# Cross-attention heads placed between chunks of the query and output projections

### What is the reference?

```python
hq = rms_norm(x, xattn_norm_g[l])
q = (hq @ w_q[l]).reshape(b, s, XA_HEADS, XA_HEAD_DIM)      # 4 heads of 256
kv = mem_n @ w_kv[l]
k, v = jnp.split(kv, 2, axis=-1)
...
sc = jnp.einsum("bshd,bmhd->bhsm", q, k).astype(jnp.float32) * xa_scale
pr = jax.nn.softmax(sc, axis=-1).astype(v.dtype)
att = jnp.einsum("bhsm,bmhd->bshd", pr, v).reshape(b, s, d)
x = x + att @ w_o[l]
...
hf = rms_norm(x, ffn_norm_g[l])
```

### What was edited?

The query projection's first half (s = 0) is computed in full. Its second half is split into pieces of four, two and two chunks, and each piece is placed between the scores of a head in the first half and the rest of that head. The output projection's first half is split likewise between the heads of the second half. `scores` and `heads` are the two parts of what was one loop body; `residual_items` makes the output projection's items without running them, and `run_items` runs some items of one half. The last head of the first half and the first of the second half are run as a pair, both scores first.

```diff
@@ -628,6 +628,15 @@
                     evac(s, ps)
                     tick()
 
+        def run_items(items, s):
+            for blk, ncol, col0, rhs, evac in items:
+                nk = len(rhs)
+                ps = P.next()
+                for kc in range(nk):
+                    MM(ps.v(), blk.v(kc * ncol + col0, kc * ncol + col0 + 128), sub(rhs[kc], s), kc == 0, kc == nk - 1)
+                evac(s, ps)
+                tick()
+
         def norm_stats_fin(s, pn):
             rs = RSB.v(s * ST, (s + 1) * ST)
             rstd_from(rs, pn[s].v())
@@ -645,7 +654,7 @@
                     reads=o.keys, dma_sem="out%d_%d" % (c, s))
                 out_tokens.append(tok)
 
-        def residual_stage(items_wo_evac, kind, gbase, apply_rate=1):
+        def residual_items(items_wo_evac, kind, gbase, apply_rate=1):
             pn = [P.take(), P.take()]
             last = kind == "final"
             lag_apply = (2, 4) if last else (0, 0)
@@ -670,8 +679,10 @@
                             defer(lambda c=c: norm_apply(s, c, kind, gbase, b, hf), 4 + lag_apply[s] + c // rate, 2 if last else s)
                 return ev
 
-            items = [(blk, ncol, col0, rhs, mk(oc)) for oc, (blk, ncol, col0, rhs) in enumerate(items_wo_evac)]
-            proj_group(items, True)
+            return [(blk, ncol, col0, rhs, mk(oc)) for oc, (blk, ncol, col0, rhs) in enumerate(items_wo_evac)]
+
+        def residual_stage(items_wo_evac, kind, gbase):
+            proj_group(residual_items(items_wo_evac, kind, gbase), True)
 
         def mem_load(b):
             for i_ in range(2):
@@ -939,33 +950,53 @@
                         ACT(VV[mc].v(jb * 512, (jb + 1) * 512), ps.v(), AF.Copy)
                         tick()
             wqb = [ring_get(l, "wq0"), ring_get(l, "wq1")]
-            proj_group([(wqb[qc // 4], 512, (qc % 4) * 128, H,
-                         (lambda s, ps, qc=qc: ACT(sub(Q[qc], s), ps.v(), AF.Identity, scale=1.0 / 16))) for qc in range(8)], True)
-            ri = 0
-            for hd in range(4):
-                for s in range(2):
-                    E = []
+            qi = [(wqb[qc // 4], 512, (qc % 4) * 128, H,
+                   (lambda s, ps, qc=qc: ACT(sub(Q[qc], s), ps.v(), AF.Identity, scale=1.0 / 16))) for qc in range(8)]
+            expd = {}
+
+            def scores(hd, s):
+                expd[hd, s] = []
+                for mc in range(2):
+                    ps = P.next()
+                    for dc in range(2):
+                        MM(ps.v(), KT[2 * hd + dc].v(mc * 128, (mc + 1) * 128), sub(Q[2 * hd + dc], s), dc == 0, dc == 1)
+                    e = EBR.next()
+                    ACT(e.v(), ps.v(), AF.Exp)
+                    expd[hd, s].append(e)
+
+            def heads(hd, s):
+                E = expd.pop((hd, s))
+                psd = P.next()
+                for mc in range(2):
+                    MM(psd.v(), ONES1.v(), E[mc].v(), mc == 0, mc == 1)
+                rd = F[(2 * hd + s) % 4]
+                ACT(rd.v(0, ST), psd.v(), AF.Ln)
+                ACT(rd.v(0, ST), rd.v(0, ST), AF.Exp, scale=-1.0)
+                for dc in range(2):
+                    pso = P.next()
                     for mc in range(2):
-                        ps = P.next()
-                        for dc in range(2):
-                            MM(ps.v(), KT[2 * hd + dc].v(mc * 128, (mc + 1) * 128), sub(Q[2 * hd + dc], s), dc == 0, dc == 1)
-                        e = EBR.next()
-                        ACT(e.v(), ps.v(), AF.Exp)
-                        E.append(e)
-                    psd = P.next()
-                    for mc in range(2):
-                        MM(psd.v(), ONES1.v(), E[mc].v(), mc == 0, mc == 1)
-                    rd = F[ri % 4]
-                    ri += 1
-                    ACT(rd.v(0, ST), psd.v(), AF.Ln)
-                    ACT(rd.v(0, ST), rd.v(0, ST), AF.Exp, scale=-1.0)
-                    for dc in range(2):
-                        pso = P.next()
-                        for mc in range(2):
-                            MM(pso.v(), VV[mc].v(hd * 256 + dc * 128, hd * 256 + (dc + 1) * 128), E[mc].v(), mc == 0, mc == 1)
-                        TT("dve", sub(ATT[2 * hd + dc], s), pso.v(), rd.v(0, ST), ALU.mult)
+                        MM(pso.v(), VV[mc].v(hd * 256 + dc * 128, hd * 256 + (dc + 1) * 128), E[mc].v(), mc == 0, mc == 1)
+                    TT("dve", sub(ATT[2 * hd + dc], s), pso.v(), rd.v(0, ST), ALU.mult)
+
+            flush_tag((0,))
+            run_items(qi, 0)
+            flush()
+            for hd in range(3):
+                scores(hd, 0)
+                run_items(qi[4:6] if hd == 1 else qi[6:8] if hd == 2 else qi[0:4], 1)
+                heads(hd, 0)
+            scores(3, 0)
+            scores(0, 1)
+            heads(3, 0)
+            heads(0, 1)
             wab = [ring_get(l, "woa0"), ring_get(l, "woa1")]
-            residual_stage([(wab[oc // 4], 512, (oc % 4) * 128, ATT) for oc in range(8)], "H", LB + 72, apply_rate=4)
+            oi = residual_items([(wab[oc // 4], 512, (oc % 4) * 128, ATT) for oc in range(8)], "H", LB + 72, apply_rate=4)
+            for hd in range(1, 4):
+                scores(hd, 1)
+                run_items(oi[2 * hd - 2:2 * hd], 0)
+                heads(hd, 1)
+            run_items(oi[6:8], 0)
+            run_items(oi, 1)
 
         def ffn(l, hf):
             LB = l * NVL
```

### Where does the old version spend its time?

One profiled execution on the slowest core, in us unless ns is written; L12 is line 12 of the kernel. 1 busy time (PEld: TensorE's weight loads), 2 busy tenths in 40 slices (PEclk: granted clock), 3 DMA queues, 4 the chain that ended last, 5 costly groups with the idle time before them and its releaser, 6 DMA issues.

```text
span 4191.3 us, 56900 instructions; the slowest of 8 cores (4155.9 to 4191.3 us)
## 1 busy us (share of the span) xinstructions
PE 3937.4 (94%) x18320; PEld 1797.1 (43%) x18320; DVE 2655.0 (63%) x3240; ACT 1983.3 (47%) x3793; POOL 203.6 (5%) x379
## 2 busy tenths in 40 slices
PE   6999999999999999989999999999999989999898
PEld 2444444444443444434444444444444434444343
DVE  4537775377764876548775387653867549665576
ACT  3445435454454543445444464434645445453544
POOL 1000001000000000000010000100000000000000
PEclk9899999999999999999999999999999999999999
DMA  6552353534752336333574434534257524352242
GB/s 129 111 91 49 67 94 71 91 53 78 145 126 51 66 64 106 66 55 52 101 153 101 85 52 80 94 65 85 51 111 141 105 44 76 67 98 53 53 76 68
DMA packets 108816, 348.20 MB, mean 83 GB/s; under 512 B 11888, under 2 KB 46960, under 8 KB 83952
## 3 DMA queue, kind: packets, MB, share of 16 engines
q0 software_dynamic: 41760, 275.11, 38.3%
q1 hardware_dynamic: 66768, 69.46, 6.2%
HBM read 586.05 MB, written 16.78 MB: 144 GB/s over the span
## 4 chain that ended last, share of the span: by engine, by line
PE 85%; ACT 6%; DVE 4%; issue 3%; DMA 1%; SPq 0%; DVEq 0%; ACTq 0%; POOLq 0%; POOL 0%
PE ps L424 85%; ACT F L397 2%; DVE H L411 2%; ACT AR L397 1%; ACT L397 1%; ACT RS L397 1%; DVE AR L728 1%; ACT SQ L397 1%; DVE X L401 1%; DMA AR<-xT 0%; DVE SQ L401 0%; ACT GB L397 0%; DMA RING<-wst 0%; DVE X L411 0%; DMA AR<-AR 0%
## 5 line engine op out<-in xcount | busy, mean ns | idle before, releaser
L424 PE MATMUL ps<-H,RING 128*128 128x512 bf16 x10240 | 2321.9, 386 | 97.9 <-DVE H L411 47.7
L424 PEld LDWEIGHTS ps<-H,RING 128*128 128x128 bf16 x10240 | 1012.1, 99 | 1366.4 <-issue 249.0
L424 PE MATMUL ps<-AR,RING 128*128 128x512 bf16 x4864 | 1085.1, 380 | 34.1 <-ACT RS L397 21.6
L397 ACT ACTIVATE AR<-ps 128x512 bf16<-128x512 f32 (+1 forms) x1024 | 602.6, 600 | 675.6 <-PE ps L424 648.4
L411 DVE SCALAR_TENSOR_TENSOR F<-AR,VEC,F 128x1024 f32<-128x1024 bf16 (+1 forms) x576 | 687.9, 1194 | 100.9 <-ACT F L397 58.2
L424 PEld LDWEIGHTS ps<-AR,RING 128*128 128x128 bf16 x4864 | 475.1, 98 | 614.9 <-issue 60.6
L401 DVE TENSOR_TENSOR X<-ps,X 128x512 f32<-128x512 f32 x512 | 341.4, 686 | 280.4 <-PE ps L424 280.4
L397 ACT ACTIVATE SQ<-X 128x512 bf16<-128x512 f32 x384 | 241.9, 631 | 575.0 <-DVE X L401 493.0
L397 ACT ACTIVATE GB<-ps 128x512 bf16<-128x512 f32 x320 | 184.0, 606 | 467.0 <-PE ps L424 466.2
L500 POOL DMA_DIRECT2D RING<-wst x280 | 149.0, 532 | 3687.3 <-PE ps L424 3667.9
L397 ACT ACTIVATE GB<-F 128x1024 bf16<-128x1024 f32 x192 | 189.4, 987 | 279.3 <-DVE F L411 278.4
(11 more groups left out here) (75 smaller groups left out, 2049.5 us busy)
## 6 DMA issues: line engine op xcount, KB each, us to landing
RING<-wst POOLq DMA_DIRECT2D x184, 1024.0 KB, 10.1
RING<-wst POOLq DMA_DIRECT2D x64, 704.0 KB, 8.4
RING<-wst POOLq DMA_DIRECT2D x32, 768.0 KB, 7.6
AR<-AR SPq DMA_DIRECT2D x256, 64.0 KB, 4.6
X<-xT SPq DMA_DIRECT2D x64, 256.0 KB, 14.2
yT<-X SPq DMA_DIRECT2D x64, 256.0 KB, 8.4
AR<-xT SPq DMA_DIRECT2D x40, 256.0 KB, 7.0
WX<-wst POOLq DMA_DIRECT2D x8, 1280.0 KB, 15.7
```

The source lines that it names most:

```text
L397: S.add("act", lambda h: h.activation(out=out.ap, in_=in_.ap, func=func, scale=s, **kw), reads=rd, writes=out.keys)
L424: S.add("pe", lambda h: h.matmul(out.ap, lhsT=lhsT.ap, rhs=rhs.ap, start=start, stop=stop), reads=lhsT.keys + rhs.keys, writes=out.keys)
```

### How fast was the old version?

| | value |
|---|---|
| time, median of 3 runs | 4167.49 us (lowest 4167.48) |
| the profiled execution's own time | 4192.85 us |
| its span (slowest core) | 4191.3 us |
| TensorE busy in the span | 3937.4 us (94%), 18320 matmuls |
| VectorE, ScalarE, GpSimd busy | 2655.0 us (63%), 1983.3 us (47%), 203.6 us (5%) |
| chain that ended last, by engine | PE 85%, ACT 6%, DVE 4%, issue 3%, DMA 1% |
| mean granted TensorE clock, share of full speed | 0.978 (core 3, the one profiled) to 0.986 |

### What was predicted before the run?

TensorE was taken to bound the kernel where the change acts, starving now and then. Eight attentions, each gaining 6.4 us less 0.3 us left, make 49 us: 4118 us predicted, range 4098 to 4142 us.

### Did it help?

Faster: a run takes 1.1% less time than it did.

The changed kernel takes 4119.4 us (two runs, 4119.4 and 4120.57) against 4167.48 us, a ratio of 0.9887 with a 95% interval of 0.9858 to 0.9915: about 48 us less; against the 4170.5 us that the kernel before took beside the experiments it is 51 us.

The account below looks back on a forecast made before the run.

Parts of the forecast that it names:

- The bound: In the heads' matmuls TensorE sets the time and starves once per head and half, waiting for ScalarE's exponentials.
- weight blocks that are released a little later: Projection weight blocks would be released at most a few microseconds later; no cost was counted.
- 6.4 us of loss per attention: The heads' 80 matmuls took 24.0 us, against 17.7 us without a gap.
- 0.3 us left over: Waiting left per attention in two of eight head-halves, where only the neighbour's four score matmuls (0.9 us) cover the exponentials.
- 0.22 us: Time per matmul, taken from 32 projection matmuls in 7.07 us, used to price 80 without a gap.
- The way to be wrong: Mixed units wait anew as residual adds queue on VectorE: about 4191 us; slower by over 2% had chance 0.03.
- 3.7: ScalarE's microseconds in an output-side unit, against TensorE's 5.7 and VectorE's 3.1, so nothing else should become the limit.
- The forecast's range: 4098 to 4142 us for the whole kernel, its width set for a granted clock that may change either way.
- the long projection chunks: Two to four chunks of 1.8 us between scores and denominator outlast two exponentials' 1.08 us, ending six of eight waits.

Follow-up runs that it names:

- query side alone: Changed kernel with only heads 0 to 2 of the first half between query projection chunks, other heads in the old order: 4145.86 us, ratio 0.993.
- output side alone: Changed kernel with only heads 1 to 3 of the second half between output projection chunks, other heads in the old order: 4150.02 us, ratio 0.994.

### Why was the prediction right?

**The main cause.** Before, each head-half made TensorE wait for ScalarE's exponentials of the scores that it had just computed. The change puts other matmuls between the two, and this alone makes the gain. It is shown by two kernels that mix no projection in. With the exponentials replaced by constant tiles in the multiplication, in the old order, the kernel took 4115, 4116 and 4139 us (the last with two of the eight cores at a lower mean clock). With the scores merely issued one head-half ahead, and the true exponentials, it took 4112 to 4117 us. The change itself took 4119 us, against 4167 to 4171 us before.

**The bound was right.** The prediction said that TensorE bounds this stretch and starves once in each head-half. TensorE's waits for exponentials, 30.8 us on core 0 before, are gone after; no other of its waits changed by more than 5 us. The prediction gave no cost to weight blocks that are released a little later, and the wait for streamed weights was 8.0 us before and 8.4 us after.

**The size was right to a third of a microsecond per attention.** The forecast was 6.4 us of loss per attention, less 0.3 us left over, eight times: 49 us and 4118 us, in a range from 4098 to 4142 us. By the trace the loss before was 24.04 - 80 x 0.216 = 6.8 us, since matmuls start 0.216 us apart and not the 0.22 us got by dividing a merged row's duration, which holds the tail of its last matmul. What is left is 0.4 us. The net is 6.4 us, or 51 us over eight attentions; the timed difference is 48 to 51 us, depending on which runs of the kernel before it is counted from.

**What is left over is another wait than the one forecast.** The 0.3 us was meant for the two heads that have no projection chunk between them, as a rest of the wait for exponentials. The 0.4 us does lie there, but TensorE waits in it for accumulators (PSUM banks) that VectorE's products of that pair still read, and these products wait for the reciprocals that ScalarE makes: eight matmuls there take 2.12 us and are worth 1.73. That the two sizes agree is luck.

**The cost is not in the idle column.** The profile names 0.51 us of idle time per head-half, 30.8 us in all, and the gain is over half as much again. A matmul of 512 columns is shown as 0.38 us long, but in a stream the next one starts after 0.216 us. When a stream breaks, the tail that the next matmul would have overlapped is lost as well, and the profile calls it busy. In a head-half this is 0.17 us before the denominator and 0.16 us inside its pair of matmuls, which take 0.76 us in place of 0.59; over 64 head-halves the two make 21 us. TensorE's busy time on core 5, with the same 18320 matmuls, shows it, in the kernel before and then with constant tiles in place of the exponentials (window, its length, then busy us of PE, PEld, DVE, ACT and POOL, granted clock, DMA share and GB/s):

```profile
0.00:4170.00 4170.00, 3911.76 (x18320) 1790.84 (x18320) 2655.01 (x3240) 1981.82 (x3793) 204.19 (x379) 0.99 0.42 84
0.00:4170.00 4170.00, 3889.62 (x18320) 1794.07 (x18320) 2654.70 (x3240) 1970.22 (x3793) 212.09 (x395) 0.99 0.42 84
```

That is 22 us less, at the same mean granted clock of 0.985. The Trainium skill, "TensorE: Matmul & The Clock Gate", section "Step-by-step: what each phase is for", gives a measured spacing of 215.7 ns for 512 columns; the 6.91 us of 32 matmuls here agree.

**The way to be wrong did not happen at its size.** The risk named was residual adds queueing on VectorE behind products that wait for ScalarE, with six free accumulators in place of eight, which would bring the whole loss back and 3 us more per attention. The queue is there (the products wait 0.85 us for the reciprocal and the add starts after them), but in such a unit VectorE works for 3.1 us and ScalarE for 3.5 (the forecast had 3.7, which is more than its terms add up to), against the 5.8 us that TensorE spends, and no matmul waits for an add. The 0.4 us of waiting for accumulators is the one place where products that wait for ScalarE hold TensorE up. The query side alone gained 24.6 us and the output side alone 20.5 us, each for three covered head-halves, and the trace shows the same 2.6 us per attention for both. The 4 us between the two times are within their intervals.

**The clock moved a little, and downwards.** The mean granted clock in the profile after was 0.983 to 0.984 on all eight cores; before it was 0.984 to 0.986 on six cores (0.978 on the other two), and 0.984 to 0.987 with the scores merely issued ahead. The traces' clock records show where: in 36 of 64 attentions (eight cores, eight each) of the kernel after, the clock fell to its lower level near the end of the output projection, behind the wait of 2.3 us. With the change on the output side alone it was 30 of 64; with it on the query side alone, before, and in the two kernels that mix no projection in, it was none. It costs little: from the first output chunk after the last head to the next stage pass 22.52 us in the median with the fall and 22.32 us without, so about 1 us in the whole kernel. The forecast's range, some 20 us either way, was set for the clock and is far wider than that.

**What the prediction left unsaid.** It credited the long projection chunks with hiding the exponentials. They are more than is needed: with the scores one head-half ahead, ten matmuls of the heads themselves, 2.2 us, stand between scores and denominator, and they suffice, although ScalarE's four operations of a head-half seemed to take longer. Their durations add up to 2.29 us, but they follow one another at 2.17 us, and TensorE needs 2.16 us. The Trainium skill, "ScalarE: Activation LUTs", section "What ACT_TABLE_LOAD costs", says that back-to-back activations overlap by about 93 ns; the trace agrees for two operations of which neither reads the other (a reciprocal's exponential from 3801.05, 0.63 us long, and the next operation from 3801.59: 0.09 us). The Trainium skill, "Perfetto Trace Analysis", section "Optimization Strategy", suggests interleaving stretches that have different busiest engines. Here the two stretches needed no interleaving, since issuing the scores ahead alone left 17.30 us for 80 matmuls, no gap at all. The simpler kernel loses 0.4 us less per attention in the trace, some 3 us in all, which the timed intervals don't tell apart.

### What carries over to other kernels?

Price a broken stream of matmuls by the distance from start to start against the pace of an unbroken stream, not by the idle time that the profile names; here the first gave 6.8 us per attention and the second 4. Before moving work between stages to hide a wait, try to issue the producer one step ahead within its own loop: it kept four tiles of exponentials live in place of two, which this kernel's ring of four already held, and gave the same gain. Where two engines are nearly level, compare the distances of starts on both, since the summed durations of an engine that overlaps its operations overstate what it needs. And compare busy times only between cores with the same granted clock: on core 5 TensorE was busy for 3898.6 us in the changed kernel, at a clock of 0.983, and for 3889.6 us in the kernel with constant tiles, at 0.985, though both have the same number of matmuls.

### What did the runs show of the hardware?

ScalarE overlaps independent operations by about 0.1 us (one from 3801.05, 0.63 us long, and the next from 3801.59), while the exponential that reads the logarithm's result starts 0.09 us after its end (3800.36 + 0.60, then 3801.05).

In the last attention of the kernel after, the granted clock fell on core 1 behind a wait of 2.33 us, and stayed at full on core 0 behind one of 2.34 us. Core 1, busy time of PE, PEld, DVE, ACT and POOL in the 16 matmuls concerned, then granted clock, DMA share and GB/s:

```profile
3860.50:3865.64 5.14, 5.14 (x17) 1.99 (x16) 4.26 (x8) 1.26 (x2) 0.00 (x0) 0.67 0.17 35
```

And core 0 at the same place:

```profile
3854.66:3858.30 3.64, 3.62 (x17) 1.47 (x15) 3.49 (x6) 0.63 (x2) 0.00 (x0) 1.00 0.29 59
```

At a mean of 0.67, between the levels of 1.2 and 2.4 GHz, the 16 matmuls took 5.30 in place of 3.62 us, yet the next stage began only 0.2 us later, counted from their start (5.36 us against 5.16 us on core 0): on core 0 the time was spent waiting 1.32 us for the sums of squares instead. In the kernel before, where the wait at this place was 1.88 us and another of 0.30 us stood 16 matmuls earlier, the clock stayed at full here in all 64 attentions. What decides between the cores was not tried.
